# Expert row gathers issued in two runs of sixteen in place of one by one in turn

## The diff under test

In each step GpSimd now issues the sixteen gathers of the first table one after the other, and then the sixteen of the second, in place of one of each in turn. Waits, slots and the consumers are the same. `lead` (2 in one step, the last that has u gathers) set the u gathers two places ahead of the v gathers; with the change it only says whether `wple` is loaded in that step.

```diff
-                    for i in range(TOPK + lead):
-                        if up and i < TOPK:
-                            k = i
+                    if up:
+                        for k in range(TOPK):
                             pool.wait_ge(u_free, g * TOPK + k + 1)
                             nc.gpsimd.tensor_tensor(tick[:, 2 * k:2 * k + 1], tick[:, 2 * TOPK + 4:2 * TOPK + 5], tick[:, 2 * TOPK + 5:2 * TOPK + 6], ALU.add)
                             nc.gpsimd.indirect_dma_start(
                                 u_ring[:, k % DEEP, :], None, u_rows,
                                 bass.IndirectOffsetOnAxis(idxu[:, e, k:k + 1], 0)).then_inc(u_in[k % DEEP], 16)
-                        if down and i >= lead:
-                            k = i - lead
+                    if down:
+                        for k in range(TOPK):
                             if not last or k < DEEP:
                                 pool.wait_ge(v_free, (g - 1) * TOPK + k + 1)
```

## What the kernel has to compute

```python
q = (xb @ w_query).reshape(PEER_BLOCK, PEER_HEADS, 2, PEER_QDIM // 2).astype(jnp.float32)
sc = jnp.einsum('thpd,hpkd->thpk', q, sub_keys.astype(jnp.float32))
sv, si = lax.top_k(sc, PEER_TOPK)
...
top_s, pos = lax.top_k(cand, PEER_TOPK)
idx = jnp.take_along_axis(cidx, pos, axis=-1)
g = jax.nn.softmax(top_s, axis=-1)
a = jax.nn.gelu(jnp.einsum('thkd,td->thk', expert_u[idx], xb).astype(jnp.float32))
return jnp.einsum('thk,thkd->td', (g * a).astype(xb.dtype), expert_v[idx])
```

## The kernel as it stood

| what | value |
|---|---|
| time, median of 3 runs | 1990.37 us (1986.71 to 1992.75) |
| span of the profiled execution | 1990.1 us |
| TensorE busy | 1587.0 us, 80% |
| VectorE busy | 1122.1 us, 56% |
| GpSimd busy | 923.5 us, 46% |
| ScalarE busy | 436.1 us, 22% |
| moved by the DMA queue of the gathers | 541.36 MB |
| granted TensorE clock, mean | 0.968 |

### One profiled run, no edit

One profiled execution on the slowest core, in us unless ns is written; L12 is line 12 of the kernel. 1 busy time (PEld: TensorE's weight loads), 2 busy tenths in 40 slices (PEclk: granted clock), 3 DMA queues, 4 the chain that ended last, 5 costly groups with the idle time before them and its releaser, 6 DMA issues.

```text
span 1990.1 us, 17044 instructions
## 1 busy us (share of the span) xinstructions
PE 1587.0 (80%) x5668; PEld 934.4 (47%) x5671; DVE 1122.1 (56%) x1533; ACT 436.1 (22%) x581; POOL 923.5 (46%) x1142
## 2 busy tenths in 40 slices
PE   6999999999567777777777777776776776689896
PEld 5998888889552223222222222322222222233475
DVE  4567646566784646646456465564655646442445
ACT  3445345334210111111101011010110101111253
POOL 0000000000577676586675866758667687573200
PEclk9999999999879999999999999999999999999998
DMA  6445535655689999999999999999999999998852
GB/s 204 158 152 169 169 127 181 220 170 169 254 316 422 396 423 402 421 405 398 423 399 408 417 405 422 398 399 420 402 422 403 402 422 386 423 421 330 315 169 85
DMA packets 130331, 648.25 MB, mean 326 GB/s; under 512 B 14124, under 2 KB 14232, under 8 KB 63720
## 3 DMA queue, kind: packets, MB, share of 16 engines
q0 software_dynamic: 74496, 541.36, 66.5%
q1 hardware_dynamic: 51408, 105.91, 15.9%
q10 hardware_dynamic: 4376, 0.29, 0.2%
HBM read 645.42 MB, written 2.10 MB: 325 GB/s over the span
## 4 chain that ended last, share of the span: by engine, by line
POOL 32%; PE 30%; issue 20%; DMA 9%; DVE 5%; ACT 1%; DVEq 1%; ACTq 1%; POOLq 0%
PE acc L1296 17%; POOL u_ring L404 11%; POOL v_ring L416 9%; POOL tick L415 7%; DMA v_ring<-in_peer_v_dram,idxv 6%; PE acc L1309 5%; POOL tick L403 5%; PE acc L1513 3%; DMA u_ring<-in_peer_u_dram,idxu 3%; DVE w_lo L754 1%; DVE u_ring L1120 1%; PE mix L1352 1%; ACT w_hi L455 1%; PE mix L1513 1%; PE mix L1362 0%
## 5 line engine op out<-in xcount | busy, mean ns | idle before, releaser
L1120 DVE CUSTOM_DVE_ANT_0 u_ring<-u_ring,xn 128x2048 f32<-128x2048 f32 x256 | 583.5, 2292 | 525.5 <-DMA u_ring<-in_peer_u_dram,idxu 525.2
L1513 PE MATMUL mix<-v_ring,diag 128*128 128x512 f32 x1024 | 487.3, 621 | 171.5 <-DMA v_ring<-in_peer_v_dram,idxv 169.6
L1513 PE MATMUL acc<-v_ring,diag 128*128 128x512 f32 x992 | 459.0, 609 | 156.0 <-DMA v_ring<-in_peer_v_dram,idxv 153.7
L1513 PEld LDWEIGHTS mix<-v_ring,diag 128*128 128x128 f32 x1024 | 191.1, 196 | 467.8 <-issue 249.3
L1513 PEld LDWEIGHTS acc<-v_ring,diag 128*128 128x128 f32 x992 | 182.4, 192 | 430.3 <-issue 257.1
L754 DVE TENSOR_TENSOR w_lo<-raw,w_hi 128x2048 fp32r<-128x2048 f32 x96 | 219.8, 2291 | 199.8 <-ACT w_hi L455 198.7
L404 POOL DMA_INDIRECT u_ring<-in_peer_u_dram,idxu x256 | 310.5, 1213 | 40.3 <-issue 32.4
L416 POOL DMA_INDIRECT v_ring<-in_peer_v_dram,idxv x256 | 273.0, 1067 | 39.0 <-issue 16.2
L636 ACT ACTIVATE diag<-ident,wgt 128x128 f32<-128x128 f32 x240 | 92.8, 399 | 880.0 <-PE mix L1513 470.1
L415 POOL TENSOR_TENSOR tick<-tick 128x1 f32<-128x1 f32 x256 | 176.2, 688 | 202.6 <-PE acc L1513 108.5
L455 ACT ACTIVATE w_hi<-raw 128x2048 fp32r<-128x2048 f32 x96 | 183.6, 1913 | 324.5 <-PE acc L1296 195.0
(11 more groups left out here) (255 smaller groups left out, 1048.3 us busy)
## 6 DMA issues: line engine op xcount, KB each, us to landing
raw<-in_w_in_dram SPq DMA_DIRECT2D x48, 1024.0 KB, 5.1
raw<-in_w_out_dram SPq DMA_DIRECT2D x16, 1024.0 KB, 5.2
raw<-in_peer_query_dram SPq DMA_DIRECT2D x16, 1024.0 KB, 5.3
raw<-in_w_ple_gate_dram SPq DMA_DIRECT2D x16, 1024.0 KB, 5.1
u_ring<-in_peer_u_dram,idxu POOLq DMA_INDIRECT x256, 15.2
v_ring<-in_peer_v_dram,idxv POOLq DMA_INDIRECT x256, 14.8
h<-in_x_dram SPq DMA_DIRECT2D x2, 1024.0 KB, 6.8
wple<-in_w_ple_dram POOLq DMA_DIRECT2D x1, 2048.0 KB, 18.0
```

The lines of the kernel that those rows point to most:

```text
L1120: V.tensor_tensor_reduce(out=u_ring[:, k % DEEP, :], in0=u_ring[:, k % DEEP, :], in1=xn2[:, b, :], scale=1.0, scalar=0.0, op0=ALU.mult, op ...
L1513: ins = T.matmul(pairs[j // 2][:, (j % 2) * CW:(j % 2 + 1) * CW], diag[:, k % DEEP, :], v_ring[:, k % DEEP, j * CW:(j + 1) * CW], start=Fa ...
```

## Measured

The kernel now needs 17.9% more time.

The changed kernel takes 2344.16 us (median of 4 runs, 2338.39 to 2348.43) against 1988.54 us before: 1.179 times as long, 95% interval 1.176 to 1.183, or 356 us more. The span of the profiled execution is 2346.6 us.

A forecast was written before the change was run, and what follows sets the result against it. It took the kernel before as bound by its gathers, 81 us a group. After, 12, 29, 3, 6, 42 and 2 us sum to 94: 13 more in 15 groups, 195 us, so 2180 us, range 2110 to 2255.

The forecast's parts named there:

- The direction and the mechanism: Expert stage: sixteen transfers in a row per user, four slots a ring, phases hardly overlapping; 195 us slower, chance 0.93.
- about 12 us: Group change: from pick 11 through the last diag, GELU, weights and top-k to the first product, about 12 us.
- 42 us: TensorE's v phase: twelve picks at its own pace, 42 us; four picks without a wait had taken 13.90 us.
- 2 us for the clock: TensorE, idle for some 35 us in each group, loses an estimated 2 us a group to its clock.
- The old group: Kernel before, one group: 16 x 4.97 = 80 us, plus 1 us for its edge, 81 us.
- the pace of the u phase: VectorE's run of u gathers keeps about 2.5 us a gather.
- 29 us to product 11: u phase, to product 11: four products at 2.2 us and eight at 2.5, 29 us.
- 3 us to issue the last u and the first v gather: After product 11: issuing u 15 and v 0 takes 3 us.
- 6 us for that one to land: Switch to the v phase: v 0 lands behind the u gathers still queued, 6 us.
- The other side: Queued slots let v picks run under top-k and u phase, small gaps vanish: about 1965 us; chance of faster 0.04.

## Review

### Why the prediction was half right

**The direction and the mechanism held.** The forecast was 2180 us, slower, because sixteen gathers in a row outrun a ring of four slots, so that VectorE and TensorE work in turns: VectorE in the u phase, while gathers of the first table come in, and TensorE in the v phase, while those of the second do. This is the main cause: a group takes 105.6 us in place of 82.0, which over fifteen groups is 354 of the 356 us lost. Runs of other lengths show it: with runs of four gathers the group took 79.5 us and the kernel 1955 us, faster than the 1991 us that the kernel before, with one of each in strict turns, took beside it; with runs of eight it took 103.4 us and 2317 us; with sixteen 105.6 us and 2344 us. Nothing is lost at the depth of the ring, and nearly everything at twice that.

**The parts of the sum that held.** The forecast added up a group from TensorE's pick 11, the twelfth, which frees the slot for the last v gather. From there to the first product of the next group it put about 12 us (measured 13.3: 2.2 to the weights and 11.1 of top-k), and for twelve picks of the v phase 42 us plus 2 us for the clock (43.9). That TensorE is the bound of its phase was shown by a kernel that adds only half of the columns in each pick: 2158 us, 186 less. The old group was put at 81 us and measured 82.0.

**The step that failed** is the pace of the u phase: "29 us to product 11 (four at 2.2 us, eight at 2.5)", then 3 us to issue the last u and the first v gather and 6 us for that one to land. Measured: 35.5 us and 12.9. That is 10.4 us in each of fifteen groups, 156 of the 164 us by which the forecast was short. The forecast took the gathers' rate of the old kernel, 2.5 us, and, in effect, issues of an undisturbed length, 0.95 us. But what GpSimd begins while VectorE runs its product is held off: a tick lasts until the product ends, up to 2.3 us, and an issue takes 2.9 us; an issue already under way when the product begins keeps its 0.95. With the product replaced by a one-input sum of the same length, the two terms were 29.3 and 10.2 us, 8.9 of the 10.4 us, and the kernel took 2214 us, 130 less. The page of the kernel before, and then the page after, had it in the issues of u gathers (count, then busy us and mean ns of one):

```profile
L404 POOL DMA_INDIRECT u_ring<-in_peer_u_dram,idxu x256 | 310.5, 1213 | 40.3 <-issue 32.4
...
L403 POOL DMA_INDIRECT u_ring<-in_peer_u_dram,idxu x256 | 375.6, 1467 | 40.9 <-issue 23.2
```

A mean of 1213 ns against a median of 955, with issues up to 3060, was the clue. Before, it cost far less. In both kernels the one-input sum takes about 300 us off GpSimd's ticks and issues (from 895 to 608 before, from 926 to 609 after), but that brought 43 us in strict turns and 130 with runs of sixteen. The likely reason is the queue: before, 15 us from issue to landing at 2.5 us a gather are about six gathers in flight, an estimate, which keep the DMA engines busy while GpSimd waits. After, a u gather lands in 8.1 us, and more of the delay goes straight into the chain slot free, tick, issue, landing, product.

The Trainium skill, "SBUF — State Buffer", section "Who interferes with whom", says that VectorE and GpSimd share a port pair as an exclusive lock, that a VectorE instruction with two SBUF inputs contends with a GpSimd instruction that reads SBUF, and that `tensor_reduce` never contends on this generation. The runs agree: issues of u gathers reached 3076 ns beside the two-input product and at most 1032 ns beside `tensor_reduce`. The page also infers that writing descriptors isn't held off by an operation that takes only the read side. Here the measurement decides otherwise: beside a plain two-input `tensor_tensor` (`w_lo<-raw,w_hi`) issues of these gathers took 2.84 us. They read their row numbers from SBUF, which may be why; that was not tested.

**The clock was a consequence and a small term.** The mean granted clock fell from 0.968 to 0.831, which looks like a cause. But the stretches view of the changed kernel puts the low clock where TensorE has nothing to do:

```profile
1230.00:1262.00 32.00, 0.00 (x0) 0.00 (x0) 23.27 (x21) 0.00 (x0) 24.73 (x22) 0.50 0.84 308
...
1275.00:1281.00 6.00, 5.67 (x8) 2.51 (x9) 0.25 (x3) 0.00 (x0) 1.17 (x2) 0.56 0.94 363
1281.00:1319.00 38.00, 38.00 (x90) 16.79 (x89) 0.00 (x0) 4.42 (x11) 12.64 (x22) 1.00 0.87 293
```

Idle, it is granted 0.50 (1.2 GHz); only the first pick of a burst is slow, in the median 6.0 us against 3.43, and then the clock is 1.00 (2.4 GHz). That is 2.6 us a group, 39 of the 354 us. From 1000 to 1400 us runs of four had a clock of 0.88 and were faster than strict turns at 0.97.

**The other side.** The way to a faster kernel named in the forecast (queued slots that let the phases overlap so that only the gaps at group changes vanish, about 1965 us) does exist, but for runs of four, not sixteen: 1955 us.

**What stays open.** Why runs of eight cost nearly as much as sixteen was read from timelines (twice the hand-overs, two thirds of the serial products and picks) and not tested by itself. No run between four and eight was made, nor was a deeper ring tried, so that the limit is the depth of the ring rests on the code and on the waits in the timelines. Of the 164 us by which the forecast was short, the held-off GpSimd was shown for 130; with it gone, 1.2 us are left in the step from product 11 to the first pick and 1.3 us from pick 11 to the first product, and why those two are longer than forecast stays open.

### What to carry to other kernels

When one queue feeds two consumers through two rings, let a run of transfers to one be no longer than its ring; then the order inside is nearly free and can even help, but at twice that length the consumers alternated here, each at its own pace plus a hand-over each way. Ask of a reordering what each consumer's own pace is when it is alone, and what work of it stands in series with the other's. A delay that is largely hidden behind a full queue costs about three times as much once the queue is short (43 us against 130 here): before counting with an undisturbed issue time, compare its mean with its median and maximum.

### What the runs showed that was not expected

- Runs of four gathers in place of strict turns make this kernel 1.7% faster (1955 us): 421 GB/s against 408 in the same stretch.
- VectorE's two-input product of 2.3 us stretches an issue of an indirect gather that GpSimd begins during it from 0.95 to 2.9 us; a one-input reduction of the same length doesn't, and neither does a multiplication of 1.2 us with one input in PSUM and one in SBUF.
- With runs of four, gaps of 2.9 and 5.9 us before a burst of four picks go with 15.56 and 16.96 us for it, and a gap of 1.8 us with 14.00: TensorE's clock comes back late after short waits too (after the gap of 5.9 us it is granted 0.50 from 1248 to 1252 us and 1.00 from 1256), here without any cost in time, since the gathers are the bound.
